# The gate and up stage of a hybrid decoder layer: token sums made ahead in spent rows, low halves shared by GpSimd and VectorE, a semaphore for each token factor, loads of the next stage spread

## The chip, the cores and the metric

The kernel runs on one core of a Trainium2 chip. Its metric is the device time of one execution in microseconds, taken as the median over runs. The core has TensorE (PE, matmuls into PSUM), VectorE (DVE), ScalarE (ACT), GpSimd (POOL) and SyncE (SP, which here only issues DMAs), each with an instruction stream of its own; they are ordered by semaphores alone.

## The reference

One decoder layer (DEPTH = 1, D_MODEL = 1024, all float32) for a prompt of 2048 tokens and 8 sample tokens: a mixer of three head groups, cross-attention, and a gated feed-forward part. The change touches the last of them, with D_FF = 2816 = 22 x 128:

```python
hn = rms_norm(x, P['g_pre_ffn'][l])
gate, ffn_buf = causal_conv(hn @ P['w_gate'][l], ffn_buf, P['ffn_conv_w'][l])
x = x + rms_norm((jax.nn.silu(gate) * (hn @ P['w_up'][l])) @ P['w_down'][l], P['g_post_ffn'][l])
```

`causal_conv` is a depthwise convolution over time of width 3. What is computed does not change.

## The kernel before

**Seven products in place of eight.** `stage_ffn_up` computes gate and up for 128 output columns at a time (one of FT = 22 column tiles) over a span of tokens. Halves.SPANS has three spans of 2 x 344, 2 x 344 and 2 x 340 tokens. Tokens are split in two halves, the contraction (1024) in two halves of 4 x 128, and the output into gate and up: a 2 x 2 x 2 block product, done with seven products (ORDER = 7) of sums of blocks, as Strassen and Winograd have it. Each product has a stationary factor from the weights (a quarter, or a sum of quarters that an earlier stage wrote to the scratch tensor `w_sum`) and a moving factor from the tokens: factors 0, 1 and 6 are quarters of the normalised tokens `hn`, and 3, 2, 5, 4 are differences (3 = a - b, 2 from 3, 5 from 2, 4 on its own). The seven results are joined on VectorE.

**Two halves of every number.** TensorE multiplies rounded float32 (fp32r), so each factor x is split: the high half is ScalarE's rounded copy (ACTIVATE Copy), the low half is x minus it, a subtraction of VectorE or GpSimd. `split_matmul` (L149) issues hi x hi, hi x lo and lo x hi: 3 x 4 = 12 matmuls of 344 columns for a product, 84 for a unit, 66 units i = 22 p + f (p the span, f the column tile).

**Who does what in a unit.** The weights come in three groups (GROUPS: products 0 to 2, 3 to 4, 5 to 6), one SP load of 256 KB for each factor. ScalarE makes the high halves of all; GpSimd the low half of group 0 (`low`, L3096, 1536 columns), VectorE those of groups 1 and 2 (L3199, 1024 columns). VectorE joins the products (L3203; `joins_6_2` needs products 2 and 1, `joins_7_5` 4 and 3, `join_4` 5, `join_3` 6), convolves the gate (`conv`, L3259 and L3261) and multiplies it with up one unit later (`mul`, L3271) after ScalarE's SiLU. SP stores it (`store`, L3030), and ahead of each store it issues the loads of the next units (`load_1`, `load_0`), behind it `load_2`.

**Opening a span.** The token factors of a span are made around the change of span. `v` (sums, f32) and `v_lo` (low halves) are the same memory (`sb_twin`), so a factor's sum can be written only when TensorE has finished with the low half of the span before. VectorE makes the four sums (`moving_sum`, L3243) and low halves 0, 1 and 6 (`moving_low`, L3237); GpSimd makes low halves 3, 2, 4, 5 (L3101), after its weights; ScalarE the high halves (L3142). One counter per engine tells TensorE which are ready (`c_vdve`, `c_vpool`). The order of each engine is written out by hand: `closes(i)` marks the last unit of a span, `opens(i)` the first.

**The next stage.** `DownFirst` holds the first data of `stage_ffn_down` in the rows of `hn`, which are free once the last span's factors are split. At unit 46 (UNITS - FT + 2) SP waits for that and calls `F.begin`, which issues 8 loads at once: ten column tiles of `w_down` in four DMAs, two of activations, the rest of the weights, and one of the residual.

## Time and profile before

| | us |
|---|---|
| median of 3 runs | 4096.99 |
| lowest and highest run | 4073.64, 4099.48 |
| the profiled execution | 4100.84 |
| its span on the core | 4098.6 |

The stage runs from about 2587 to 3551 us of the span. Its first matmul starts at 2599.56. Of the 40 slices of the page it covers about ten. The page's costliest groups are this stage's matmuls, three groups of 1848 with 596 us each; 73.4 us of TensorE's idle time stand ahead of them. GpSimd's weight halves (66, 255.1 us) and VectorE's multiplication (66, 222.7 us, 3374 ns each) follow.

How to read it: a row of a timeline gives the start in us from the span's start, the duration, the engine, the line of the kernel, the operation, output and inputs, and in brackets the time for which the engine had been idle before it and what released it. Rows of the same kind that follow one another are merged (x2, x4), and their duration is that of all. The granted clock is 1.0 at 2.4 GHz and 0.5 at 1.2 GHz.

### The profile page before, as it was taken

The numbers are of one execution on the slowest core, as the hardware profiler recorded it, in microseconds if no ns is written. First come the engines' busy times: TensorE is split into PE (matmuls) and PEld (weight loads), VectorE is DVE, ScalarE is ACT, GpSimd is POOL, SyncE is SP. The second block draws the span as 40 slices with busy tenths as digits, with TensorE's granted clock in tenths as the row PEclk, the third lists the DMA queues.
The fourth block names the chain that finished last, engine by engine and source line by source line (L and its number), as shares of the span: only waits on it lengthen the run. The fifth ranks groups of instructions, "written<-read, shape, count | busy, mean of one in ns | idle before, by whom it ended". The sixth has DMA issues, their size and how long they took to land. (4 is left out here: it accounts for less than half of the span.)

```text
span 4098.6 us, 55854 instructions
## 1 busy us (share of the span) xinstructions
PE 3707.4 (90%) x20703; PEld 3151.2 (77%) x20703; DVE 2532.9 (62%) x3916; ACT 1843.7 (45%) x3073; POOL 752.7 (18%) x438
## 2 busy tenths in 40 slices
PE   8999999696888888689889999699899889899999
PEld 7889999444777777578745556599899889777777
DVE  3235441596888888788547653688888979721111
ACT  5531222586989989555422232333333323411111
POOL 0012221001434434100013100323332322100000
PEclk9999999766999999889999999899999999999999
DMA  3255656601011111321144321354345465422222
GB/s 117 93 183 148 185 183 200 152 9 44 28 50 34 36 42 39 94 79 33 58 166 122 127 93 41 112 167 163 129 163 172 141 213 172 160 73 88 83 73 66
DMA packets 273772, 444.12 MB, mean 108 GB/s; under 512 B 35404, under 2 KB 168196, under 8 KB 263404
## 3 DMA queue, kind: packets, MB, share of 16 engines
q1 hardware_dynamic: 267740, 394.76, 29.7%
q0 software_dynamic: 3456, 46.14, 4.4%
q8 instruction: 145, 2.38, 0.2%
q14 instruction: 95, 0.78, 0.1%
q10 hardware_dynamic: 2336, 0.07, 0.0%
HBM read 338.14 MB, written 149.61 MB: 119 GB/s over the span
## 5 line engine op out<-in xcount | busy, mean ns | idle before, releaser
L156 PE MATMUL fu_p_m<-fu_v_hi,fu_w_hi 128*128 128x344 f32 (+1 forms) x1848 | 596.1, 323 | 73.4 <-POOL fu_v_lo L3101 33.1
L156 PE MATMUL fu_p_m<-fu_v_hi,fu_w_lo 128*128 128x344 f32 (+1 forms) x1848 | 596.5, 323 | 0.0
L156 PE MATMUL fu_p_m<-fu_v_lo,fu_w_hi 128*128 128x344 f32 (+1 forms) x1848 | 595.7, 322 | 0.0
L1833 ACT ACTIVATE sn_junk<-sc_score,sl_nfb 128x768 bf16<-128x768 f32 (+11 forms) x384 | 551.0, 1437 | 4.3 <-DVE sl_nfb L1813 4.1
L3096 POOL TENSOR_TENSOR fu_w_lo<-fu_w,fu_w_hi 128x1536 fp32r<-128x1536 f32 x66 | 255.1, 3865 | 897.2 <-ACT fu_w_hi L3121 897.2
L156 PEld LDWEIGHTS fu_p_m<-fu_v_hi,fu_w_hi 128*128 128x128 f32 x1848 | 352.4, 191 | 76.9 <-POOL fu_v_lo L3101 33.9
L156 PEld LDWEIGHTS fu_p_m<-fu_v_lo,fu_w_hi 128*128 128x128 f32 x1848 | 352.5, 191 | 0.0
L156 PEld LDWEIGHTS fu_p_m<-fu_v_hi,fu_w_lo 128*128 128x128 f32 x1848 | 352.3, 191 | 0.0
L156 PE MATMUL fp_p_o<-fp_hn_hi,h_w_hi 128*128 128x412 f32 (+1 forms) x840 | 295.9, 352 | 14.1 <-DVE h_hn_lo L464 8.8
L156 PE MATMUL fp_p_o<-fp_hn_hi,h_w_lo 128*128 128x412 f32 (+1 forms) x840 | 294.6, 351 | 0.0
L156 PE MATMUL fp_p_o<-h_hn_lo,h_w_hi 128*128 128x412 f32 (+1 forms) x840 | 294.2, 350 | 0.0
L3420 PE MATMUL fd_p_o<-fd_w_hi,fd_a_hi 128*128 128x512 f32 x680 | 271.9, 400 | 20.0 <-DVE all_hn_lo L3493 20.0
L2714 PE MATMUL mc_p_mix<-wt_w_out,mc_mix 128*128 128x512 f32 x544 | 254.3, 608 | 24.6 <-DMA wt_w_out<-in_w_out 9.6
L3422 PE MATMUL fd_p_o<-fd_w_hi,all_hn_lo 128*128 128x512 f32 x680 | 265.2, 390 | 0.0
L3132 ACT ACTIVATE fu_w_hi<-fu_w 128x1024 fp32r<-128x1024 f32 x66 | 70.0, 1061 | 359.2 <-DMA fu_w<-scratch_w_sum 294.5
L3271 DVE TENSOR_TENSOR fu_acc<-fu_acc,fu_up 128x688 f32<-128x688 f32 (+1 forms) x66 | 222.7, 3374 | 0.9 <-ACT fu_acc L3166 0.9
L434 ACT ACTIVATE fp_raw<-fp_p_o 128x412 f32<-128x412 f32 (+1 forms) x105 | 53.8, 513 | 365.5 <-PE fp_p_o L156 284.3
L2714 PEld LDWEIGHTS mc_p_mix<-wt_w_out,mc_mix 128*128 128x128 f32 x544 | 99.1, 193 | 135.2 <-issue 127.1
L3203 DVE TENSOR_TENSOR fu_raw<-fu_p_m,fu_raw 128x344 f32<-128x344 f32 (+1 forms) x264 | 128.7, 508 | 89.7 <-PE fu_p_m L156 87.5
L156 PEld LDWEIGHTS fp_p_o<-fp_hn_hi,h_w_hi 128*128 128x128 f32 x840 | 159.0, 189 | 14.7 <-issue 8.9
L3479 DVE TENSOR_TENSOR all_hn_lo<-all_hn,fd_a_hi 128x1280 fp32r<-128x1280 f32 x34 | 50.7, 1492 | 191.0 <-ACT fd_a_hi L3441 191.0
L3420 PEld LDWEIGHTS fd_p_o<-fd_w_hi,fd_a_hi 128*128 128x128 f32 x680 | 128.2, 189 | 50.2 <-issue 24.1
(501 smaller groups left out, 8408.4 us busy)
## 6 DMA issues: line engine op xcount, KB each, us to landing
fu_w<-scratch_w_sum SPq DMA_DIRECT2D x264, 256.0 KB, 3.1
fu_w<-in_w_quarter SPq DMA_DIRECT2D x198, 256.0 KB, 3.6
scratch_w_sum<-in_w_quarter POOLq DMA_DIRECT2D x6, 5632.0 KB, 36.7
all_hn<-scratch_act SPq DMA_DIRECT2D x34, 640.0 KB, 4.6
scratch_act<-fu_acc SPq DMA_DIRECT2D x44, 344.0 KB, 2.5
scratch_conv<-fp_acc SPq DMA_DIRECT2D x14, 1028.0 KB, 6.5
scratch_halves<-fp_acc_lo SPq DMA_DIRECT2D x14, 1024.0 KB, 7.6
scratch_w_sum<-scratch_w_sum POOLq DMA_DIRECT2D x2, 5632.0 KB, 21.1
```

The costliest lines, as they stand in the source:

```text
L156: last = pe.matmul(out, a, b, start=k == 0, stop=k == n - 1)
L434: act.activation(raw[:, i.u, 3 + at:3 + at + n], ps[:, c, 0:n], ACT.Copy).then_inc(c_raw, 1)
L1833: act.activation(self.junk[0:p, j % 2, 0:w], src, ACT.Sign, bias=self.nfb[0:p, n:n + 1].bitcast(F32), accum_out=self.cnt[0:p, n:n + 1]).th ...
L2714: last = pe.matmul(p_mix[:, c], mix[:, t % 2, k], wo[:, k, bass.ts(c, CHUNK)], start=k == 0, stop=k == KT - 1)
L3096: pool.tensor_tensor(low_of(0), factors(i, 0), high_of(0).bitcast(F32), ALU.subtract).then_inc(c_lo[0], 1)
L3132: act.activation(high_of(2), factors(i, 2), ACT.Copy).then_inc(c_hi[2], 1)
L3203: dve.tensor_tensor(dst, a, b, op).then_inc(c_ed, 1)
L3271: dve.tensor_tensor(acc[:, 0:m], acc[:, 0:m], up[:, 0:m], ALU.mult).then_inc(c_mul, 1)
L3420: pe.matmul(ps[:, t % 2, c], a_hi[:, j % RING, i], w_hi[u][:, i, n], start=f == 0, stop=False)
L3422: last = pe.matmul(ps[:, t % 2, c], a_lo[:, j % RING, i], w_hi[u][:, i, n], start=False, stop=False)
L3479: dve.tensor_tensor(a_lo[:, j % RING], a32[:, j % RING], a_hi[:, j % RING].bitcast(F32), ALU.subtract).then_inc(c_alo, 1)
```

## The change

- The sums of a span p > 0 are made ahead: by GpSimd, in units 4, 6, 8 and 10 of span p - 1, and written to the rows of `hn` of that span, all of whose factors are split by then (`SLOT`, `moving`).
- In the first span VectorE makes three sums, GpSimd sum 4, and they stay in `v`; the order around that opening is written out anew. The first unit's weights of group 0 are loaded, rounded and split one factor at a time (`c_w_one`, `high_first`, `low_first`), the low halves by VectorE.
- Low halves of the tokens: in the first span GpSimd 3, 4 and VectorE 0, 1, 2, 5, 6; in the others GpSimd 2, 3, 5 and VectorE 0, 1, 4, 6.
- Each factor has its own semaphores for sum, high half and low half (`c_vsum`, `c_vhi`, `c_vlo`), in place of one per engine.
- VectorE's wait for `c_extra` (the convolution's coefficients) moves from the top of its stream to the first `conv`. ScalarE's wait for `c_zero` moves behind its first copies.
- `F.begin` issues one load in each of units 46 to 59 instead of eight in unit 46; the ten column tiles of `w_down` come one at a time.

```diff
+        PLAIN = {0: (0, 0), 1: (1, 0), 6: (1, 1)}
+        SLOT = {3: (0, 0), 2: (0, 1), 5: (1, 0), 4: (1, 1)}
...
+        def moving(p, o):
+            n = Halves.SPANS[p][1]
+            if o in PLAIN:
+                return quarter(p, *PLAIN[o])
+            if p:
+                return quarter(p - 1, *SLOT[o])[:, :, 0:n]
+            return val[:, o, :, 0:n]
+
+        def moving_sum(eng, p, o):
...
+            eng.tensor_tensor(moving(p, o), a, b, ALU.subtract).then_inc(c_vsum[o], 1)
+
+        def moving_low(eng, p, o):
...
+            eng.wait_ge(c_vhi[o], p + 1)
...
+            eng.tensor_tensor(v_lo[:, o, :, 0:n], moving(p, o), v_hi[:, o, :, 0:n].bitcast(F32),
+                              ALU.subtract).then_inc(c_vlo[o], 1)
...
                     if i == UNITS - FT + 2:
-                        sp.wait_ge(c_vdve, 3 * len(Halves.SPANS))
-                        sp.wait_ge(c_vpool, 4 * len(Halves.SPANS))
-                        F.begin(sp, A)
+                        for o in range(O):
+                            sp.wait_ge(c_vlo[o], len(Halves.SPANS))
+                    if i >= UNITS - FT + 2:
+                        F.begin(sp, A, i - (UNITS - FT + 2))
                     if i:
                         store(i - 1)
...
+                moving_sum(pool, 0, 4)
+                moving_low(pool, 0, 3)
+                moving_low(pool, 0, 4)
+                for i in range(1, UNITS):
+                    p, f, u = unit(i)
                     low(i)
                     if opens(i):
...
+                        moving_low(pool, p, 2)
+                        moving_low(pool, p, 3)
+                        moving_low(pool, p, 5)
+                    if p < LAST and f in (4, 6, 8, 10):
+                        if f == 4:
+                            for o in range(O):
+                                pool.wait_ge(c_vlo[o], p + 1)
+                        moving_sum(pool, p + 1, {4: 3, 6: 2, 8: 5, 10: 4}[f])
...
-                dve.wait_ge(c_extra, 16)
...
+                moving_sum(dve, 0, 3)
+                moving_sum(dve, 0, 2)
+                moving_low(dve, 0, 0)
+                low_first(0)
+                moving_low(dve, 0, 1)
+                low_first(1)
+                moving_sum(dve, 0, 5)
+                moving_low(dve, 0, 2)
+                low_first(2)
+                low(0, 1)
+                moving_low(dve, 0, 5)
...
                     if closes(i):
-                        moving_low(p, 0, 0, 0)
-                        moving_low(p, 1, 1, 0)
...
+                        moving_low(dve, p, 0)
+                        moving_low(dve, p, 1)
+                    joins_7_5(i)
+                    join_4(i)
                     if i + 1 < UNITS:
                         low(i + 1, 1)
                     if closes(i):
-                        n = Halves.SPANS[p][1]
-                        dve.wait_ge(c_tsum, 4 * p + 1)
-                        moving_sum(p, 2, quarter(p, 1, 1), val[:, 3, :, 0:n])
...
+                        moving_low(dve, p, 4)
+                    join_3(i)
+                    if i == 0:
+                        dve.wait_ge(c_extra, 16)
+                    conv(i)
...
-    def begin(self, sp, A):
+    def begin(self, sp, A, n):
+
+        if n == 0:
+            self.load_a(sp, A, 0)
+        elif n <= self.H:
+            self.load_w(sp, A, n - 1)
...
```

How it moves instructions, at three places. VectorE around the second opening, from the multiplication of unit 20 to the convolution of unit 21, before:

```order
L3271 TENSOR_TENSOR fu_acc<-fu_acc,fu_up 128x688
L3237 TENSOR_TENSOR fu_v_lo<-all_hn,fu_v_hi 128x1376 x2
L3203 TENSOR_TENSOR fu_u<-fu_raw,fu_p_m 128x344
L3203 TENSOR_TENSOR fu_up<-fu_p_m,fu_u 128x344
L3203 TENSOR_TENSOR fu_raw<-fu_p_m,fu_raw 128x344
L3243 TENSOR_TENSOR fu_v<-all_hn 128x1376
L3203 TENSOR_TENSOR fu_up<-fu_p_m,fu_u 128x344
L3199 TENSOR_TENSOR fu_w_lo<-fu_w,fu_w_hi 128x1024
L3243 TENSOR_TENSOR fu_v<-all_hn,fu_v 128x1376 x2
L3203 TENSOR_TENSOR fu_raw<-fu_p_m,fu_raw 128x344
L3243 TENSOR_TENSOR fu_v<-all_hn 128x1376
L3259 TENSOR_SCALAR fu_acc<-fu_raw,fu_extra 128x688
```

and now:

```order
L3290 TENSOR_TENSOR fu_acc<-fu_acc,fu_up 128x688
L3017 TENSOR_TENSOR fu_v_lo<-all_hn,fu_v_hi 128x1376 x2
L3233 TENSOR_TENSOR fu_u<-fu_raw,fu_p_m 128x344
L3233 TENSOR_TENSOR fu_up<-fu_p_m,fu_u 128x344
L3233 TENSOR_TENSOR fu_raw<-fu_p_m,fu_raw 128x344
L3233 TENSOR_TENSOR fu_up<-fu_p_m,fu_u 128x344
L3229 TENSOR_TENSOR fu_w_lo<-fu_w,fu_w_hi 128x1024
L3017 TENSOR_TENSOR fu_v_lo<-all_hn,fu_v_hi 128x1376
L3233 TENSOR_TENSOR fu_raw<-fu_p_m,fu_raw 128x344
L3278 TENSOR_SCALAR fu_acc<-fu_raw,fu_extra 128x688
```

The four sums (L3243) are gone, and a third low half (factor 4) stands behind the weights. GpSimd over the first span and the second opening, before:

```order
L3096 TENSOR_TENSOR fu_w_lo<-fu_w,fu_w_hi 128x1536
L3101 TENSOR_TENSOR fu_v_lo<-fu_v,fu_v_hi 128x1376 x4
L3096 TENSOR_TENSOR fu_w_lo<-fu_w,fu_w_hi 128x1536 x22
L3101 TENSOR_TENSOR fu_v_lo<-fu_v,fu_v_hi 128x1376 x4
L3096 TENSOR_TENSOR fu_w_lo<-fu_w,fu_w_hi 128x1536 x22
```

and now:

```order
L3008 TENSOR_TENSOR fu_v<-all_hn 128x1376
L3017 TENSOR_TENSOR fu_v_lo<-fu_v,fu_v_hi 128x1376 x2
L3115 TENSOR_TENSOR fu_w_lo<-fu_w,fu_w_hi 128x1536 x4
L3008 TENSOR_TENSOR all_hn<-all_hn 128x4x344
L3115 TENSOR_TENSOR fu_w_lo<-fu_w,fu_w_hi 128x1536 x2
L3008 TENSOR_TENSOR all_hn<-all_hn 128x4x344
L3115 TENSOR_TENSOR fu_w_lo<-fu_w,fu_w_hi 128x1536 x2
L3008 TENSOR_TENSOR all_hn<-all_hn 128x4x344
L3115 TENSOR_TENSOR fu_w_lo<-fu_w,fu_w_hi 128x1536 x2
L3008 TENSOR_TENSOR all_hn<-all_hn 128x4x344
L3115 TENSOR_TENSOR fu_w_lo<-fu_w,fu_w_hi 128x1536 x12
L3017 TENSOR_TENSOR fu_v_lo<-all_hn,fu_v_hi 128x1376 x3
```

Its four sums (L3008, on `all_hn`) stand singly between weight subtractions, and three low halves instead of four at the opening. VectorE at the first opening now:

```order
L3225 MEMSET fu_raw 128x2x2
L3008 TENSOR_TENSOR fu_v<-all_hn 128x1376
L3008 TENSOR_TENSOR fu_v<-all_hn,fu_v 128x1376
L3017 TENSOR_TENSOR fu_v_lo<-all_hn,fu_v_hi 128x1376
L3294 TENSOR_TENSOR fu_w_lo<-fu_w,fu_w_hi 128x512
L3017 TENSOR_TENSOR fu_v_lo<-all_hn,fu_v_hi 128x1376
L3294 TENSOR_TENSOR fu_w_lo<-fu_w,fu_w_hi 128x512
L3008 TENSOR_TENSOR fu_v<-all_hn,fu_v 128x1376
L3017 TENSOR_TENSOR fu_v_lo<-fu_v,fu_v_hi 128x1376
L3294 TENSOR_TENSOR fu_w_lo<-fu_w,fu_w_hi 128x512
L3229 TENSOR_TENSOR fu_w_lo<-fu_w,fu_w_hi 128x1024
L3017 TENSOR_TENSOR fu_v_lo<-fu_v,fu_v_hi 128x1376
```

The sums 3, 2 and 5 stand ahead of the low halves that need them, and the weights of group 0 (L3294) are VectorE's in this one unit.

## Rows read from the trace of the kernel before

**Rows 1.** The page's first part: busy us (share of the span) xinstructions.

```profile
PE 3707.4 (90%) x20703; PEld 3151.2 (77%) x20703; DVE 2532.9 (62%) x3916; ACT 1843.7 (45%) x3073; POOL 752.7 (18%) x438
```

**Rows 2.** Timeline of VectorE: start us, us, line op, [idle before <-releaser]; joins of five units.

```profile
2793.16 0.94 DVE L3203 TENSOR_TENSOR fu_raw<-fu_p_m,fu_raw 128x344 f32<-128x344 f32 x2 [1.15 <-PE fu_p_m L156]
...
3274.90 0.93 DVE L3203 TENSOR_TENSOR fu_raw<-fu_p_m,fu_raw 128x340 f32<-128x340 f32 x2 [0.62 <-PE fu_p_m L156]
...
3316.89 0.93 DVE L3203 TENSOR_TENSOR fu_raw<-fu_p_m,fu_raw 128x340 f32<-128x340 f32 x2 [2.17 <-PE fu_p_m L156]
...
3408.31 0.93 DVE L3203 TENSOR_TENSOR fu_raw<-fu_p_m,fu_raw 128x340 f32<-128x340 f32 x2 [0.62 <-PE fu_p_m L156]
...
3421.37 0.93 DVE L3203 TENSOR_TENSOR fu_raw<-fu_p_m,fu_raw 128x340 f32<-128x340 f32 x2 [0.54 <-PE fu_p_m L156]
```

**Rows 3.** Timeline of TensorE, only rows after gaps; the third opening repeats the second.

```profile
2614.08 0.66 PE L156 MATMUL fu_p_m<-fu_v_hi,fu_w_hi 128*128 128x344 f32 x1 [8.48 <-POOL fu_v_lo L3101]
...
2626.17 0.42 PE L156 MATMUL fu_p_m<-fu_v_hi,fu_w_hi 128*128 128x344 f32 x1 [2.62 <-DVE fu_v_lo L3237]
...
2923.34 0.66 PE L156 MATMUL fu_p_m<-fu_v_hi,fu_w_hi 128*128 128x344 f32 x1 [12.38 <-POOL fu_v_lo L3101]
...
2933.17 0.42 PE L156 MATMUL fu_p_m<-fu_v_hi,fu_w_hi 128*128 128x344 f32 x1 [1.66 <-DVE fu_w_lo L3199]
...
2938.72 0.66 PE L156 MATMUL fu_p_m<-fu_v_hi,fu_w_hi 128*128 128x344 f32 x1 [3.39 <-DVE fu_v_lo L3237]
...
3304.38 0.65 PE L156 MATMUL fu_p_m<-fu_v_hi,fu_w_hi 128*128 128x340 f32 x1 [12.80 <-DVE fu_w_lo L3199]
```

**Rows 4.** Timeline of VectorE around the second opening.

```profile
2899.18 0.94 DVE L3203 TENSOR_TENSOR fu_raw<-fu_p_m,fu_raw 128x344 f32<-128x344 f32 x2 [2.24 <-PE fu_p_m L156]
...
2901.17 4.18 DVE L3271 TENSOR_TENSOR fu_acc<-fu_acc,fu_up 128x688 f32<-128x688 f32 x1
...
2905.27 3.08 DVE L3237 TENSOR_TENSOR fu_v_lo<-all_hn,fu_v_hi 128x1376 fp32r<-128x1376 f32 x2
...
2909.67 1.58 DVE L3243 TENSOR_TENSOR fu_v<-all_hn 128x1376 f32<-128x1376 f32 x1
...
2916.28 4.05 DVE L3243 TENSOR_TENSOR fu_v<-all_hn 128x1376 f32<-128x1376 f32 x1
...
2948.12 0.94 DVE L3203 TENSOR_TENSOR fu_raw<-fu_p_m,fu_raw 128x344 f32<-128x344 f32 x2 [2.60 <-PE fu_p_m L156]
```

**Rows 5.** Timeline of GpSimd around the second opening.

```profile
2900.79 3.82 POOL L3096 TENSOR_TENSOR fu_w_lo<-fu_w,fu_w_hi 128x1536 fp32r<-128x1536 f32 x1 [8.63 <-ACT fu_w_hi L3121]
...
2914.39 16.01 POOL L3101 TENSOR_TENSOR fu_v_lo<-fu_v,fu_v_hi 128x1376 fp32r<-128x1376 f32 x4 [9.78 <-DVE fu_v L3243]
```

**Rows 6.** GpSimd by line: duration ns min/median/max, first and last start.

```profile
L3101 POOL TENSOR_TENSOR fu_v_lo<-fu_v,fu_v_hi x12: 3124/4090/4495, 2605.1 to 3240.4; 128x1376 fp32r<-128x1376 f32 x8, 128x1360 fp32r<-128x1360 f32 x4
L3096 POOL TENSOR_TENSOR fu_w_lo<-fu_w,fu_w_hi x66: 3421/3875/4652, 2593.8 to 3527.6; 128x1536 fp32r<-128x1536 f32 x66
L645 POOL TENSOR_TENSOR all_hn<-all_hn,mc_rbc x4: 3214/3220/3227, 2187.1 to 2282.2; 128x1024 f32<-128x1024 f32 x4
```

**Rows 7.** TensorE, PEld, VectorE, ScalarE, GpSimd busy, then clock, DMA share, GB/s.

```profile
2923.30:2933.20 9.90, 8.20 (x37) 7.91 (x37) 9.83 (x7) 3.13 (x4) 7.10 (x2) 0.75 0.00 0
...
3291.00:3304.30 13.30, 0.58 (x4) 0.31 (x2) 4.77 (x10) 3.40 (x6) 0.00 (x0) 0.60 0.91 327
```

**Rows 8.** Timelines of VectorE, ScalarE and SP's queue; late loads and a store.

```profile
2597.82 3.09 DVE L3237 TENSOR_TENSOR fu_v_lo<-all_hn,fu_v_hi 128x1376 fp32r<-128x1376 f32 x2 [10.10 <-DMA fu_extra<-in_ffn_extra]
...
3300.72 1.06 ACT L3132 ACTIVATE fu_w_hi<-fu_w 128x1024 fp32r<-128x1024 f32 x1 [21.04 <-DMA fu_w<-scratch_w_sum]
...
3419.48 1.06 ACT L3132 ACTIVATE fu_w_hi<-fu_w 128x1024 fp32r<-128x1024 f32 x1 [6.39 <-DMA fu_w<-scratch_w_sum]
...
3406.15 0.43 SPq L3008 DMA_DIRECT2D fu_w<-scratch_w_sum  x1
...
3414.49 0.33 SPq L3030 DMA_DIRECT2D scratch_act<-fu_acc  x1
```

More of the change, by code:

```diff
@@ L2960, in stage_ffn_up @@
         LAST = len(Halves.SPANS) - 1
+        FIRST = Halves.GROUPS[0][1]
         UNITS = len(Halves.SPANS) * FT
@@ L2972, in stage_ffn_up @@
         ps = [s.ps(f"m{o}", [P, CHUNK]) for o in range(O)]
+        c_w_one = s.sems("w_one", FIRST)
         c_w0, c_w1, c_w2 = s.sems("w0", 2), s.sem("w1"), s.sem("w2")
@@ L2983, in stage_ffn_up @@
         closes = lambda i: (i + 1) % FT == 0 and i + 1 < UNITS
-        vhi_at = {o: n for n, o in enumerate((0, 1, 3, 2, 5, 4, 6))}
+        done_0 = lambda i: i + FIRST
+        PLAIN = {0: (0, 0), 1: (1, 0), 6: (1, 1)}
+        SLOT = {3: (0, 0), 2: (0, 1), 5: (1, 0), 4: (1, 1)}
         def quarter(p, k, half):
             return hn[:, k * HK:(k + 1) * HK, Halves.tokens(p, half)]
+        def moving(p, o):
[6 more added lines that the diff above has]
+        def moving_sum(eng, p, o):
+            a, b = {3: (quarter(p, 0, 1), quarter(p, 0, 0)), 2: (quarter(p, 1, 1), moving(p, 3)),
+                    5: (quarter(p, 1, 0), moving(p, 2)), 4: (quarter(p, 1, 1), quarter(p, 0, 1))}[o]
+            if o == 2:
+                eng.wait_ge(c_vsum[3], p + 1)
+            if o == 5:
+                eng.wait_ge(c_vsum[2], p + 1)
+            eng.tensor_tensor(moving(p, o), a, b, ALU.subtract).then_inc(c_vsum[o], 1)
+        def moving_low(eng, p, o):
+            n = Halves.SPANS[p][1]
+            eng.wait_ge(c_vhi[o], p + 1)
+            if o == 2 and p == 0:
+                eng.wait_ge(c_vsum[5], 1)
+            if o == 3 and p == 0:
+                eng.wait_ge(c_vsum[2], 1)
+            eng.tensor_tensor(v_lo[:, o, :, 0:n], moving(p, o), v_hi[:, o, :, 0:n].bitcast(F32),
+                              ALU.subtract).then_inc(c_vlo[o], 1)
         def factors(i, g):
@@ L3007, in load @@
                         name, which = Halves.SOURCE[o]
-                        sp.dma_start(factors(i, g)[:, o - at], A[name][which, i % FT]).then_inc(sem, 16)
+                        sp.dma_start(factors(i, g)[:, o - at], A[name][which, i % FT]).then_inc(sem or c_w_one[o], 16)
                 def load_0(i):
                     if i < UNITS:
-                        wait(sp, c_lo[0], i - 1)
+                        if i >= 2:
+                            sp.wait_ge(c_lo[0], done_0(i - 2))
                         load(i, 0, c_w0[i % 2])
@@ L3032, in _ @@
                 sp.wait_ge(c_sum, 16 * sum(len(v) for v in Halves.SUM_STEPS.values()))
-                load_0(0)
+                load(0, 0, None)
                 load_1(0)
@@ L3136, in moving_high @@
                     wait(act, c_prod, O * (p * FT - 1) + o + 1)
-                    if o in (0, 1, 6):
-                        src = quarter(p, *((0, 0), (1, 0), None, None, None, None, (1, 1))[o])
-                    else:
-                        act.wait_ge(c_tsum, 4 * p + {3: 1, 2: 2, 5: 3, 4: 4}[o])
-                        src = val[:, o, :, 0:n]
-                    act.activation(v_hi[:, o, :, 0:n], src, ACT.Copy).then_inc(c_vhi, 1)
+                    if o not in PLAIN:
+                        act.wait_ge(c_vsum[o], p + 1)
+                    act.activation(v_hi[:, o, :, 0:n], moving(p, o), ACT.Copy).then_inc(c_vhi[o], 1)
                 def first(i):
@@ L3166, in silu @@
                     act.activation(acc[:, 0:m], acc[:, 0:m], ACT.Silu).then_inc(c_act, 1)
+                moving_high(0, 0)
+                high_first(0)
+                moving_high(0, 1)
+                high_first(1)
+                moving_high(0, 2)
+                high_first(2)
+                moving_high(0, 3)
+                high_1(0)
+                moving_high(0, 4)
+                moving_high(0, 5)
+                moving_high(0, 6)
                 act.wait_ge(c_zero, 1)
-                for i in range(-1, UNITS):
+                for i in range(UNITS):
                     p = (i + 1) // FT
-                    if i >= 0:
-                        high_2(i)
-                        carry_in(i)
-                        first(i)
-                        if opens(i):
-                            moving_high(i // FT, 6)
+                    high_2(i)
+                    if opens(i) and i:
+                        moving_high(i // FT, 6)
+                    carry_in(i)
+                    first(i)
                     if closes(i):
@@ L3371, in stage_ffn_down @@
         c_mm, c_s, c_v, c_eps = s.sem("mm"), s.sem("s"), s.sem("v"), s.sem("eps")
-        group_of = {f: g for g, (lo, hi) in enumerate(groups) for f in range(lo, hi)}
         N = 2 * NT
```

130 lines of the change are left out of this document (45 added, 85 removed).

## The prediction, made before the changed kernel ran

> **What bounds the kernel now.** I read the page's first part first: TensorE is busy for 90% of the span [rows 1], so only time in which it stands still, or runs at the lower clock, can be won. The stage that the change touches issues 66 units (3 token spans of 22 column tiles) of 7 products of 12 matmuls. Undisturbed, a unit takes 13.25 us in the first two spans (VectorE's first pair of joins, which waits for TensorE's third product, starts at 2793.16 and, eight units later, at 2899.18) and 13.06 us in the last (3408.31 and 3421.37) [rows 2, 4]; a product is a seventh of it, 1.89 us.
>
> Next the timeline of TensorE, searched for gaps over 0.3 us: they stand at the three openings of a span and at one place two units into the last span [rows 3]. What each costs in full, lower clock included, comes from the joins. Second opening: joins at 2899.18 and, two units later, at 2948.12, so 48.94 - 26.50 = 22.4 us lost [rows 4], of which 12.38 + 1.66 + 3.39 = 17.4 us are gaps [rows 3]. The other 5 us are the clock: in the 9.9 us behind the 12.38 us gap its mean is 0.75 [rows 7], a mix of 1.2 and 2.4 GHz. The third opening repeats it. Last span: joins at 3274.90 and 3316.89, two units apart, so 41.99 - 26.12 = 15.9 us lost around one gap of 12.80 us [rows 2, 3].
>
> Why an opening takes so long shows in the timelines of VectorE and GpSimd [rows 4, 5]. The sums are made late, each high half after its sum, the low half after that. And **two-input work of the two engines does not overlap**: VectorE's multiplication starts at 2901.17 beside GpSimd's subtraction (2900.79 to 2904.61) and takes 4.18 us, though the lone sum at 2909.67, twice as many elements, takes 1.58 us; the same sum at 2916.28 takes 4.05 us beside GpSimd's low halves; those four take 16.01 us, though one can take 3.12 us [rows 4, 5, 6]. The ends fit turns: an instruction that waits gets the next turn, however soon the other engine has another one ready. Joins read PSUM and are not held. So an opening ends when all the turns ahead of the last low half have been taken.
>
> **The change, part by part.** A turn is 3.1 us for GpSimd on a token factor and 3.4 us on its weights (the shortest of 66), 1.55 us for VectorE on a token factor, 1.15 us on 1024 and 0.6 us on 512 weight columns, 0.8 us for the multiplication [rows 4 to 6]; the shorter ones are in proportion to their elements.
>
> *Second and third opening.* VectorE loses four sums there; GpSimd makes them in units 4, 6, 8 and 10 of the span before. VectorE gains the low half of factor 4; GpSimd keeps three (2, 3, 5). On the clock of the trace: the multiplication still ends at 2905.35, for it waits for GpSimd's weights as before. But GpSimd now has a low half ready and takes the turn, to 2908.45. VectorE's low half 0 ends at 2910.0 (today at about 2906.8, half way through the pair at 2905.27, so product 0 starts 3 us **later**), GpSimd's factor 3 at 2913.1, VectorE's low half 1 at 2914.6, GpSimd's factor 5 at 2917.7 with the joins beside it, the weights for products 3 and 4 at 2918.8, low half 4 at 2920.4, one join and the convolution (about 2.9 us) at 2923.3, two joins 2924.2, weights 2925.4, multiplication 2926.2, GpSimd's next weights 2929.6, low half 6 at 2931.1. Product 6 of the first unit is the last that waits: 2931.1 instead of 2938.72 [rows 3], **7.6 us earlier**, 15.2 us at the two. Were all six products ahead of it at half speed (3.8 us), they would end at 2933.5; I don't take that, since today only part of such a stretch is slow. What is slow behind product 6 stays as it is (it follows a gap of 3.39 us today, of 2 to 4 us then).
>
> *First opening.* Today VectorE waits 10.10 us, until 2597.82, for a small load that only the convolution needs [rows 8]; that wait moves to the convolution, so VectorE starts at 2587.7: sum 3, GpSimd's sum 4 and sum 2 in turns to 2593.9; low half 0 and 512 weight columns 2596.0 (product 0); low half 1 2597.5; GpSimd's factor 3 2600.6; weights 2601.2 (product 1); GpSimd's factor 4 2604.3; sum 5 2605.9; low half 2 and weights 2608.0: product 2, today at 2614.08. At half speed it ends at 2611.8; two joins and weights 2613.9, GpSimd's weights 2617.3, low half 6 2618.8. Product 6 starts there against 2626.17 [rows 3]: **7.3 us**. The first weights, now awaited one by one, are no later than today, when they are in before 2597.82 too.
>
> *Loads of the down projection.* Today a batch of 8, some 8 MB, stands ahead of a store and of the next weights on SP's queue; ScalarE waits 21.04 us for weights queued behind it, at a DMA share of 0.91 [rows 7, 8]. Now one load of 0.5 to 1 MB goes out in each of 14 units, behind the weight loads and some 8 us ahead of the next store (in a unit of today the last weight load is issued at 3406.15, the store at 3414.49) [rows 8]. All **15.9 us** go.
>
> *Costed at nothing.* GpSimd's eight early sums: each takes its turn behind the multiplication and holds VectorE's next weights, due 1.9 us later, for 1.2 us. VectorE is idle 1.15 to 2.60 us ahead of the joins there [rows 2, 4], which hides it. Were a sum to take 4.3 us, the delay would be 2.4 us, and still no wait of TensorE, which uses those weights half a unit later. ScalarE's wait for the memset goes; it hid nothing.
>
> **The unknown size** is GpSimd on strided rows: its token halves read a packed tile today, then rows of the normalised tokens. From below: no change, 3.1 us. From above: its operation on such rows with a spread operand, 3.22 us for 1024 columns [rows 6], so 4.3 us for 1376. That adds 3 x 1.2 us to each later opening and 1.2 us to the first, 8.4 us. I take the lower end, as rows of 344 are nearer to the packed form than a spread operand is. On the other side, if the last low half got its turn ahead of GpSimd's weights, 3.4 us more would go at each opening.
>
> **Sum.** 7.3 + 15.2 + 15.9 = 38.4 us (30 to 49). The profiled execution took 4100.84 us (span 4098.6), the median of three runs is 4096.99, 3.9 us less. Off the median: **4058 us**, 0.94% less. About 1% is what a measurement of this kernel can tell from no change, so the forecast lies just within.
>
> **Rivals.**
> 1. *More than forecast, about 4046 us.* The last low halves get their turns first (10 us), and 2 to 3 of the 5 us of low clock go with the long gap. For it: the gaps become shorter. Against: the number of turns is fixed, only their order is open. Chance 0.20.
> 2. *The openings stay as they are, about 4081 us.* GpSimd's turns of 4.3 us take 3.6 us of the 7.6, and two more stretches of low clock, at 5 us for three gaps today some 1.7 us each, take the rest; only the loads' 15.9 us remain. For it: product 0 starts later, and one long gap becomes several. Against: VectorE's four sums do leave the opening. The Trainium skill (Perfetto Trace Analysis, Optimizing Scalar/DVE Operations) warns that moving work between VectorE and GpSimd might not help, since they share an SBUF port; by that rule the openings would give nothing. Chance 0.13.
> 3. *Slower: about 4140 us.* The 14 spread loads delay the second group of weights in each unit. ScalarE takes it up when it lands (3419.48, after 6.39 us of waiting) and needs 1.06 us, VectorE 1.2 us, and product 5 wants it two products after the joins at 3421.37, at 3425.1 [rows 2, 8]: 3.4 us to spare. A delay of x per unit costs 14 (x - 3.4) us. It bites from 3.4 us on, cancels the 38.4 us at x = 6.1 us, and gives 4140 us at 9.2 us. Against: half a MB lasts 1.6 us at the batch's 327 GB/s [rows 7], and the queue has 8 us for it. Chance 0.05.
> 4. *The forecast:* 0.62.
>
> **Chances and range.** Faster by over 1% needs 41 us: rival 1 and a third of the forecast's chance, 0.41. Within 1%: the rest of it and rival 2, 0.54. Slower by over 1%: 0.05. The range runs from 4036 us (rival 1, less 10 us since single runs of today reach 23 us under their median) to 4082 us (rival 2).
>
> **What would show it.** Gone: the gap of 12.80 us before weights in the last span, and the 8 us gap of the first opening. At each later opening three to five gaps of 0.5 to 4 us in place of one of 12 us, and 15 us lost over two units instead of 22.4. GpSimd's low halves 3.1 to 4.7 us each. Wrong would be: product 0 of a later opening on time (then the turns go otherwise), early sums over 4.3 us, or any TensorE wait for weights in units 46 to 60.

## The result, and the profile after

The changed kernel takes **4057.5 us** (median of five executions, 4023.1 to 4060.8) against 4097.4 us; the ratio is 0.989, 95% interval 0.985 to 0.994. The profiled execution took 4060.83 us, its span is 4059.0. 4058 us was forecast.

The whole time is a poor ruler here (last section), so the traces are read by a shorter one: the **stage length**, from the last TensorE group of the stage in front (eight matmuls) to the first matmul of the down stage. Timeline of TensorE, rows after gaps: start us, us, line op, out<-in, xcount, [idle before <-releaser]; before first, then after.

```profile
2583.26 1.97 PE L2721 MATMUL mc_p_t<-cs_masks,mc_ho 128*128 128x128 f32 x8 [6.00 <-DVE mc_ho L2512]
...
3566.26 0.76 PE L3420 MATMUL fd_p_o<-fd_w_hi,fd_a_hi 128*128 128x512 f32 x1 [20.01 <-DVE all_hn_lo L3493]
```

```profile
2584.35 1.97 PE L2721 MATMUL mc_p_t<-cs_masks,mc_ho 128*128 128x128 f32 x8 [6.01 <-DVE mc_ho L2512]
...
2597.02 0.65 PE L156 MATMUL fu_p_m<-fu_v_hi,fu_w_hi 128*128 128x344 f32 x1 [10.71 <-DVE fu_w_lo L3294]
2602.07 0.66 PE L156 MATMUL fu_p_m<-fu_v_hi,fu_w_hi 128*128 128x344 f32 x1 [1.24 <-DVE fu_w_lo L3294]
...
2618.87 0.39 PE L156 MATMUL fu_p_m<-fu_v_hi,fu_w_hi 128*128 128x344 f32 x1 [0.67 <-DVE fu_v_lo L3017]
...
2899.64 0.43 PE L156 MATMUL fu_p_m<-fu_v_hi,fu_w_hi 128*128 128x344 f32 x1 [0.32 <-POOL fu_w_lo L3115]
...
2916.92 0.51 PE L156 MATMUL fu_p_m<-fu_v_hi,fu_w_hi 128*128 128x344 f32 x1 [4.70 <-DVE fu_w_lo L3229]
2922.52 0.40 PE L156 MATMUL fu_p_m<-fu_v_hi,fu_w_hi 128*128 128x344 f32 x1 [1.93 <-issue]
...
3207.69 0.62 PE L156 MATMUL fu_p_m<-fu_v_hi,fu_w_hi 128*128 128x340 f32 x1 [3.19 <-issue]
...
3228.13 0.62 PE L156 MATMUL fu_p_m<-fu_v_hi,fu_w_hi 128*128 128x340 f32 x1 [3.44 <-issue]
...
3525.71 0.76 PE L3452 MATMUL fd_p_o<-fd_w_hi,fd_a_hi 128*128 128x512 f32 x1 [19.87 <-DVE all_hn_lo L3525]
```

The stage lasted 3566.26 - 2583.26 = 983.0 us and now lasts 941.4, **41.6 us less**. The last product that waits at each opening is product 6 in both kernels, so it cuts the gain into pieces (us from the stage's start; before from [rows 3] and, for the third opening, a gap at 3252.44):

| piece | before | after | gained in it | forecast |
|---|---|---|---|---|
| first opening, to its product 6 | 42.9 | 34.5 | 8.4 | 7.3 |
| to product 6 of the second | 355.5 | 338.2 | 8.9 | 7.6 |
| to product 6 of the third | 669.2 | 643.8 | 8.1 | 7.6 |
| to the down stage (the batch of loads) | 983.0 | 941.4 | 16.2 | 15.9 |
| sum | | | 41.6 | 38.4 |

The gap of 12.80 us [rows 3] is gone, and no other of over 0.3 us follows the third opening. Each later opening has several gaps, 9.4 and 10.0 us in all, where there were 17.4 and 17.2.

How the second opening runs now, VectorE first, then GpSimd (start us, us):

```profile
2891.85 0.94 DVE L3233 TENSOR_TENSOR fu_raw<-fu_p_m,fu_raw 128x344 f32<-128x344 f32 x2 [1.16 <-PE fu_p_m L156]
...
2893.84 0.87 DVE L3290 TENSOR_TENSOR fu_acc<-fu_acc,fu_up 128x688 f32<-128x688 f32 x1
2894.62 6.41 DVE L3017 TENSOR_TENSOR fu_v_lo<-all_hn,fu_v_hi 128x1376 fp32r<-128x1376 f32 x2
...
2910.02 2.92 DVE L3278 TENSOR_SCALAR fu_acc<-fu_raw,fu_extra 128x688 f32<-128x688 f32 x1
...
2931.96 0.94 DVE L3233 TENSOR_TENSOR fu_raw<-fu_p_m,fu_raw 128x344 f32<-128x344 f32 x2 [3.61 <-PE fu_p_m L156]
```

```profile
2894.91 4.68 POOL L3115 TENSOR_TENSOR fu_w_lo<-fu_w,fu_w_hi 128x1536 fp32r<-128x1536 f32 x1 [10.87 <-ACT fu_w_hi L3139]
2899.53 13.04 POOL L3017 TENSOR_TENSOR fu_v_lo<-all_hn,fu_v_hi 128x1376 fp32r<-128x1376 f32 x3
```

Between the joins lie two units: 40.1 us, 13.6 of them lost where 22.4 were [rows 4]. The multiplication takes 0.87 us here, not 4.18 [rows 4]: it is done before GpSimd asks for a turn. Two low halves of VectorE then last 6.41 us instead of 3.1, because GpSimd's weights (2894.91) come between. In the third opening the multiplication comes second again (4.19 us at 3199.02). Which engine asks first follows ScalarE's copy of GpSimd's weights. It starts 1.50 us behind VectorE's pair of joins (2891.85) in the second opening, and 0.04 us behind it (3197.03) in the third:

```profile
2893.35 1.47 ACT L3139 ACTIVATE fu_w_hi<-fu_w 128x1536 fp32r<-128x1536 f32 x1
...
3197.07 1.48 ACT L3139 ACTIVATE fu_w_hi<-fu_w 128x1536 fp32r<-128x1536 f32 x1
```

All seven kernels with this order ahead of the openings (the changed one, 2, 3, 4, 6, 8, 11) agree: 1.4 to 1.7 us and a multiplication of 0.86 or 0.87 us in the second opening, 0.04 or 0.05 us and 4.16 to 4.20 us in the third. In the second opening ScalarE had waited 5.3 to 5.5 us for a weight load shortly before; in the third it had not. That this load decides it was not tested.

### The profile page after: what moved, and what is told of

It is laid out like the page before. It is cut to its first block and busy times, and to the rows that moved or that the text cites. A ratio compares the mean times of both kernels' runs of the same rounds, so it can differ in the third digit from the quotient of the medians.

```text
span 4059.0 us, 56000 instructions
## 1 busy us (share of the span) xinstructions
PE 3711.2 (91%) x20703; PEld 3149.5 (78%) x20703; DVE 2530.0 (62%) x3914; ACT 1842.8 (45%) x3075; POOL 765.0 (19%) x442
## 5 line engine op out<-in xcount | busy, mean ns | idle before, releaser
L156 PEld LDWEIGHTS fu_p_m<-fu_v_hi,fu_w_hi 128*128 128x128 f32 x1848 | 350.7, 190 | 39.3 <-DVE fu_w_lo L3294 16.2
L156 PE MATMUL fp_p_o<-fp_hn_hi,h_w_hi 128*128 128x412 f32 (+1 forms) x840 | 295.6, 352 | 13.5 <-DVE h_hn_lo L464 8.8
L3229 DVE TENSOR_TENSOR fu_w_lo<-fu_w,fu_w_hi 128x1024 fp32r<-128x1024 f32 x132 | 173.0, 1311 | 0.0
```

The costliest lines, as they stand in the source:

```text
L156: last = pe.matmul(out, a, b, start=k == 0, stop=k == n - 1)
L3229: dve.tensor_tensor(low_of(g), factors(i, g), high_of(g).bitcast(F32), ALU.subtract).then_inc(c_lo[g], 1)
```

## The experiments

Stage lengths of all kernels, from one profile each; in every profile 532.1 to 533.3 us follow it. Two things move by up to 1 us without an edit to them: product 6 of the first opening starts 34.4 to 34.6 us into the stage in five of the kernels whose first opening is the changed kernel's, but at 35.2 in kernel 7 and 35.4 in kernels 3 and 4, and the stretch behind the third opening lasts 312.7 to 313.8 us where it holds the batch of loads. Differences under 1 us (6, 10, 11) tell nothing. The medians come from several chips.

| kernel | stage, us | against | median, us (executions) |
|---|---|---|---|
| before | 983.0 | | 4097.4 (5) |
| changed | 941.4 | before: -41.6 | 4057.5 (5) |
| 1 before + spread loads | 966.2 | before: -16.8 | 4081.2 (11) |
| 2 changed, loads in one batch | 957.1 | changed: +15.7 | 4069.9 (10) |
| 3 changed, later low halves on VectorE | 939.6 | changed: -1.7 | 4042.6 (4) |
| 4 changed, early sums made twice | 950.9 | changed: +9.6 | 4040.6 (8) |
| 5 before + small load awaited later | 977.7 | before: -5.3 | 4092.5 (8) |
| 6 changed, loads in batches of 1 to 4 | 941.9 | changed: +0.5 | 4037.5 (2) |
| 7 changed, reordered | 927.9 | changed: -13.5 | 4042.9 (6) |
| 8 changed, sums made late | 960.2 | changed: +18.8 | 4074.9 (8) |
| 9 = 7, first opening's low halves on VectorE | 925.3 | 7: -2.6 | 4031.9 (4) |
| 10 = 9, and its sum 4 | 925.1 | 9: -0.2 | 4012.2 (4) |
| 11 changed, again | 941.6 | changed: +0.2 | 4035.8 (4) |

### 1 and 2: the two halves of the change apart

```diff
 # 1: the kernel before
-                        F.begin(sp, A)
+                    if i >= UNITS - FT + 2:
+                        F.begin(sp, A, i - (UNITS - FT + 2))
 # 2: the changed kernel, at unit 46
-                    if i >= UNITS - FT + 2:
-                        F.begin(sp, A, i - (UNITS - FT + 2))
+                        for n in range(14):
+                            F.begin(sp, A, n)
```

> The kernel before with nothing changed but the loads of the down projection: one in each of units 46 to 59 instead of eight in unit 46. Theory (the batch alone makes the loss in the last span, and single loads fit between the weight loads and the next store): the joins of units 46 and 48 stand 26.1 us apart instead of 41.99, no gap over 0.3 us in the last span behind its opening, the execution 15.9 us shorter, 4081 us against 4097; the three openings unchanged (22.4 us lost at the second). Rival (the spread loads cost a little in each of 14 units): shorter by less than 13 us, with gaps of 0.3 to 1 us before products 5 in units 46 to 59.

> The changed kernel with the loads of the down projection issued all together in unit 46, as fourteen DMAs of the same 8 MB. Theory (the parts are independent and add up): 16 us longer than the changed kernel, 24 us shorter than before, one gap of 12 to 13 us two units into the last span. Rival (the openings' gain depends on the spread loads, for instance through the store queue): the openings change too, or the sum of the two single gains is off from the whole by more than 5 us.

Measured: 4081.2 us (eleven executions) and 4069.9 us (ten); stages 16.8 us under before and 15.7 over the changed kernel. The batch brings back the gap before weights, here the one of TensorE in kernel 2:

```profile
3275.09 0.65 PE L156 MATMUL fu_p_m<-fu_v_hi,fu_w_hi 128*128 128x340 f32 x1 [13.78 <-DVE fu_w_lo L3229]
```

The loads are worth 16 to 17 us and the openings 25.9; together 42.7 against 41.6 measured for both. They add to within about 1 us, and neither hides the other.

### 3: the low halves of the later openings on VectorE alone

```diff
-                    if opens(i):
-                        moving_low(pool, p, 2)
-                        moving_low(pool, p, 3)
-                        moving_low(pool, p, 5)
 # VectorE: + moving_low(dve, p, 2) behind p, 1; + p, 3 ahead of and p, 5 behind p, 4
```

> The changed kernel with the low halves of factors 2, 3 and 5 at the second and third opening made by VectorE instead of GpSimd, in the places where TensorE next needs them. Theory of turns (two-input work of the two engines never overlaps, so an opening ends when all turns are taken, 3.1 us for one on GpSimd and 1.55 us for the same on VectorE): product 6 of the opening's first unit starts 3 x 1.55 = 4.7 us earlier at each, so 9 us off the execution; 9 us lost over the two units instead of 13.6 and 14.0. Rival (GpSimd relieves VectorE by working beside it): 3 x 1.55 = 4.7 us later at each, 18 us lost, the execution 9 us longer. The memory page's rule of an exclusive port stands with the first.

Measured: 1.7 us less, a miss: of what was expected one fifth came. Read to product 6 of each opening, the two later openings gained 1.9 and 1.3 us, a third of the expected 9; 0.9 us were lost at the first opening, which the edit does not touch, and 0.6 behind the third. VectorE did six low halves in 7.91 + 4.59 us, yet TensorE still waited 3.89 us, and for something else. TensorE, then VectorE, of kernel 3:

```profile
2888.29 0.42 PE L156 MATMUL fu_p_m<-fu_v_hi,fu_w_hi 128*128 128x344 f32 x1 [3.89 <-DVE fu_w_lo L3225]
```

```profile
2878.69 4.59 DVE L3017 TENSOR_TENSOR fu_v_lo<-all_hn,fu_v_hi 128x1376 fp32r<-128x1376 f32 x3
...
2884.35 1.90 DVE L3276 SCALAR_TENSOR_TENSOR fu_acc<-fu_raw,fu_extra,fu_acc 128x688 f32<-128x688 f32 x2
2886.17 0.93 DVE L3229 TENSOR_TENSOR fu_raw<-fu_p_m,fu_raw 128x344 f32<-128x344 f32 x2
2887.02 1.21 DVE L3225 TENSOR_TENSOR fu_w_lo<-fu_w,fu_w_hi 128x1024 fp32r<-128x1024 f32 x1
```

The last piece of weights (1.21 us of work) stood behind a join, the convolution and two joins of the next unit. So who makes the low halves mattered less than what stands in VectorE's queue ahead of the awaited instruction. That gave kernel 7.

### 4 and 8: what the early sums cost, and what they are worth

```diff
 # 4: in moving_sum, for p > 0, the same sum once more in front
+                eng.tensor_tensor(moving(p, o), a, b, ALU.subtract).then_inc(c_twice[o], 1)
+                eng.wait_ge(c_twice[o], p)
 # 8: GpSimd's early sums go; VectorE makes them at the opening (behind waits for the last span's low halves)
+                        moving_sum(dve, p, 3)
+                        moving_sum(dve, p, 2)      # behind its low half 1
+                        moving_sum(dve, p, 5)
+                        moving_sum(dve, p, 4)      # ahead of its low half 4
```

> The changed kernel with each of GpSimd's eight early sums computed twice, one behind the other. Theory (VectorE's idle time ahead of its joins hides them): a second turn of 3.1 us is taken after VectorE's weight half, and holds the scalar multiplication of the convolution, 1 to 2.5 us more; the next joins start at most 1 us late, TensorE shows no gap over 0.3 us in units 4 to 11 of a span, the execution stays within 2 us. Rival (each early sum costs TensorE a part of its 3 us): gaps in those units, the execution 8 to 25 us longer.

> The changed kernel with the sums of the second and third span made by VectorE at the opening (3 and 2 behind low half 1, 5 and 4 ahead of low half 4), still in the spent rows. Theory of turns: four more turns of 1.55 us, 6.2 us more at each opening, and 1 to 3 us of waiting for GpSimd's turns between them: 20 to 23 us lost over the two units, as much as before the change, and 13 to 18 us more on the execution. Rival (where the sums are made matters little, the gain is from each factor's own semaphore): at most 3 us more at each opening.

One early sum per unit costs nothing, as forecast. GpSimd, then VectorE, of the changed kernel, the early sum of GpSimd's unit 6:

```profile
2685.19 3.80 POOL L3008 TENSOR_TENSOR all_hn<-all_hn 128x1376 f32<-128x1376 f32 x1
```

```profile
2687.70 2.37 DVE L3229 TENSOR_TENSOR fu_w_lo<-fu_w,fu_w_hi 128x1024 fp32r<-128x1024 f32 x1
```

VectorE's weights take 2.37 us instead of 1.22 there, and TensorE shows no gap between the first and second opening. Twice is another matter (kernel 4; GpSimd, VectorE, TensorE):

```profile
2652.80 3.79 POOL L3010 TENSOR_TENSOR all_hn<-all_hn 128x1376 f32<-128x1376 f32 x1
2656.67 4.04 POOL L3012 TENSOR_TENSOR all_hn<-all_hn 128x1376 f32<-128x1376 f32 x1
```

```profile
2655.31 2.37 DVE L3233 TENSOR_TENSOR fu_w_lo<-fu_w,fu_w_hi 128x1024 fp32r<-128x1024 f32 x1
...
2658.14 2.95 DVE L3282 TENSOR_SCALAR fu_acc<-fu_raw,fu_extra 128x688 f32<-128x688 f32 x1
```

```profile
2665.06 0.42 PE L156 MATMUL fu_p_m<-fu_v_hi,fu_w_hi 128*128 128x344 f32 x1 [0.72 <-DVE fu_w_lo L3233]
```

The second sum holds the convolution too (2.95 us instead of 0.58), and the stage is 9.6 us longer. Each of the eight gaps, of 0.62 to 0.74 us, stands ahead of product 5 of a unit with a doubled sum; from join to join that unit and the next are together 1.2 to 1.4 us longer, 10.5 us in all. The gaps are half of that; where TensorE loses the other half was not separated. The first opening adds 0.9 and the second takes 1.5 us less, neither with a doubled sum. That was a second miss: the cover was thought to be wider, and the recorded rival (8 to 25 us longer, with gaps) came true. The idle time of VectorE ahead of its joins hides one turn of GpSimd and not two. Made late (kernel 8), the sums cost 18.8 us over two openings, a little over what was expected; the gaps there grow from 9.4 and 10.0 to 15.6 and 15.1 us. So the early sums carry the whole gain of the two later openings, 17.0 us; the rest of the change there, a semaphore for each factor and the new division of the low halves, gives nothing without them: 312.9 and 315.4 us from product 6 to product 6, where it was 312.6 and 313.7 before.

### 5: the small load that only the convolution needs

```diff
-                dve.wait_ge(c_extra, 16)
                 for i in range(-1, UNITS):
...
+                        if i == 0:
+                            dve.wait_ge(c_extra, 16)
                         conv(i)
```

> The kernel before with nothing changed but VectorE's wait for the convolution's coefficients, moved from the top of its stream to the first convolution. Theory (of the first opening's gain the larger part is this wait, the rest is the order of the turns): product 2 starts about 21 us after the stage's first load instead of 26.5, product 6 about 33 us after it instead of 38.6; 5 us off the execution. Rival (the chain of GpSimd's low halves sets the first opening and the wait is hidden behind it): product 2 within 1 us of before.

5.3 us of the stage, but not all at the opening. VectorE's first low half starts 5.9 us into the stage, not 14.6, and the first three gaps of TensorE, 14.33, 8.48 and 2.62 us before, are 13.00, 4.94 and 2.22. Product 2 starts 4.2 us and product 6 4.3 us earlier (38.6 us into the stage, not 42.9), where 5.6 were expected; the other 1.1 us fell behind the third opening, which the edit does not touch. So 4.3 of the first opening's 8.4 us come from one moved wait; the whole execution, 4092.5 us against 4096.0, could not have told.

### 6: how small the batches must be

```diff
-                    if i >= UNITS - FT + 2:
-                        F.begin(sp, A, i - (UNITS - FT + 2))
+                    for n in {46: [0], 49: [1, 2], 52: [3, 4, 5],
+                              55: [6, 7, 8, 9], 59: [10, 11, 12, 13]}.get(i, []):
+                        F.begin(sp, A, n)
```

> The changed kernel with the fourteen loads of the down projection in batches of 1, 2, 3, 4 and 4, in units 46, 49, 52, 55 and 59. It measures from which size a batch delays TensorE. Theory (half a MB takes 1.3 to 1.6 us of all DMA engines, some 8 us stand free ahead of the next store, and 3.4 us more are to spare behind it): no gap for 1, 2 and 3, at most 2 us for 4. Rival (any batch delays the weights behind it by its own length, less 3.4 us): a gap of about 1 us at 3 and 3 us at 4.

Two executions took 4039.4 and 4035.7 us. The stage is 941.9 us, 0.5 us longer, and TensorE has no gap behind the third opening. The longest wait of ScalarE for weights in the last span stands behind the second batch of four, one unit after it:

```profile
3411.28 1.06 ACT L3154 ACTIVATE fu_w_hi<-fu_w 128x1024 fp32r<-128x1024 f32 x1 [8.03 <-DMA fu_w<-scratch_w_sum]
```

In the changed kernel it is 5.4 to 5.8 us in all units but one (6.29), so these four loads delay the weights by some 2.3 us (the first four, by 1.1), inside the 3.4 us that the prediction worked out as spare. Batches of up to four cost nothing that matters; fourteen at once cost 15.7 us.

### 7: VectorE's queue at a later opening in the order in which TensorE asks

```diff
 # the changed kernel; GpSimd's low halves at later openings go as in 3
+                    if closes(i):
+                        moving_low(dve, p, 0)
                     joins_6_2(i)
-                    low(i, 2)
+                    if not (opens(i) and i):
+                        low(i, 2)
+                    if closes(i):
+                        moving_low(dve, p, 1)
...
+                        moving_low(dve, p, 3)
                         moving_low(dve, p, 4)
+                        low(i + 1, 2)
+                        moving_low(dve, p, 5)
+                        moving_low(dve, p, 6)
                     join_3(i)
 # ScalarE: its high half of the next unit's first weights ahead of carry_out and silu
```

> A version meant to be faster: the changed kernel, with all low halves of the tokens at the second and third opening on VectorE, low half 0 ahead of the joins of the last unit, low half 1 ahead of the multiplication, the weights of group 2 and low halves 5 and 6 ahead of the convolution, and ScalarE's copy of GpSimd's weights for the unit after ahead of the SiLU. Theory of turns: the last waiting product starts about 5.7 us late by gaps instead of 9 to 10, 6 to 8 us lost over the two units instead of 14, so 12 to 16 us off the changed kernel: 4043 us against 4057. Rival (the order matters little, the number of turns all): no more than the three moved low halves give, 9 us. Second rival (low half 0 ahead of the joins delays them and the weights of product 5 of the unit before): a gap ahead of product 5 of units 21 and 43.

13.5 us of the stage, as expected; six executions have a median of 4042.9 us. All gaps of its later openings, ahead of products 3 and 5 (TensorE):

```profile
2905.68 0.39 PE L156 MATMUL fu_p_m<-fu_v_hi,fu_w_hi 128*128 128x344 f32 x1 [1.83 <-issue]
2913.08 0.39 PE L156 MATMUL fu_p_m<-fu_v_hi,fu_w_hi 128*128 128x344 f32 x1 [1.86 <-issue]
...
3203.21 0.39 PE L156 MATMUL fu_p_m<-fu_v_hi,fu_w_hi 128*128 128x340 f32 x1 [0.64 <-issue]
3210.57 0.40 PE L156 MATMUL fu_p_m<-fu_v_hi,fu_w_hi 128*128 128x340 f32 x1 [3.38 <-issue]
```

Two gaps each, 3.7 and 4.0 us, where kernel 3 has 8.6 and 8.3. There is none ahead of product 5 of units 21 and 43, where the second rival would have put one. The two engines do the same work as in kernel 3; 11.7 us come from order alone, VectorE's and, at one place, ScalarE's.

### 9 and 10: no sharing at the first opening either

```diff
 # 9: kernel 7, first opening
                 moving_sum(pool, 0, 4)
-                moving_low(pool, 0, 3)
-                moving_low(pool, 0, 4)
...
                 low(0, 1)
+                moving_low(dve, 0, 3)
+                moving_low(dve, 0, 4)
 # 10: also
-                moving_sum(pool, 0, 4)
                 moving_low(dve, 0, 3)
+                moving_sum(dve, 0, 4)
```

> From the reordered kernel, the two low halves that GpSimd still makes at the first opening (products 3 and 4) are made by VectorE; GpSimd keeps only the sum of product 4 there. Read by the stage's length, from the last mixing product in front of it to the first product of the down stage: 927.9 us in the reordered kernel, 941.4 in the changed one. Theory (VectorE and GpSimd take turns, so two-input work given to GpSimd makes VectorE's next instruction wait while it runs): in the first opening VectorE's weight half for product 1 takes 3.63 us instead of 0.68 and its sum of product 5 takes 4.51 instead of 1.59, together 5.87 us lost to GpSimd's two low halves, and done by VectorE itself they cost 2 x 1.58 = 3.16, later in the row. Products 1 and 2 then start without a wait for VectorE: the stage is 3 to 4.5 us shorter, near 924. Rival (the two engines really work beside each other and sharing is worth what GpSimd makes): VectorE gets 3.2 us more to do and the stage is 2 to 3 us longer, near 930.5.

> The same, and the sum of product 4 at the first opening is VectorE's too, so GpSimd makes nothing for the moving factors there (it keeps the early sums of the later openings). Theory of turns: VectorE's first sum takes 1.59 us instead of 4.49, the first product starts up to 1.3 us earlier (less if ScalarE's halves or the weights' loads are what it waits for), and the stage ends 0 to 1.3 us earlier than in the kernel beside it. Rival (real overlap): 1.5 us later.

> The changed kernel unaltered, for its time beside the two others on one chip. Its stage should again last 941.4 us within 1, whatever the whole execution takes; the whole execution should fall in either of two groups, near 4025 or near 4057 us, by the time at which the stage begins (near 2550 or near 2582 us). The two others should differ from it by 17 us, like against like.

The sign is that of turns; the size is a little under the forecast (2.6 us, not 3 to 4.5). GpSimd and VectorE at the first opening of the changed kernel:

```profile
2598.09 6.91 POOL L3017 TENSOR_TENSOR fu_v_lo<-fu_v,fu_v_hi 128x1376 fp32r<-128x1376 f32 x2 [6.29 <-ACT fu_v_hi L3161]
```

```profile
2598.39 3.63 DVE L3294 TENSOR_TENSOR fu_w_lo<-fu_w,fu_w_hi 128x512 fp32r<-128x512 f32 x1
2601.94 4.51 DVE L3008 TENSOR_TENSOR fu_v<-all_hn,fu_v 128x1376 f32<-128x1376 f32 x1
```

and VectorE in kernel 9, the same two operations and, later, its weights for product 5:

```profile
2596.09 0.68 DVE L3291 TENSOR_TENSOR fu_w_lo<-fu_w,fu_w_hi 128x512 fp32r<-128x512 f32 x1
2596.69 1.58 DVE L3008 TENSOR_TENSOR fu_v<-all_hn,fu_v 128x1376 f32<-128x1376 f32 x1
...
2606.99 3.63 DVE L3226 TENSOR_TENSOR fu_w_lo<-fu_w,fu_w_hi 128x1024 fp32r<-128x1024 f32 x1
```

Two low halves given to GpSimd cost VectorE 2.95 + 2.93 us of waiting; done by itself they cost 3.2 us. The gaps ahead of products 1, 2 and 6 (1.24, 3.20 and 1.48 us in kernel 7) are gone, and one of 3.28 us stands ahead of product 5: its weights take 3.63 us instead of 1.22, beside GpSimd's weights for the next unit (2605.06, 4.47 us). What is left of sharing costs there now.

Kernel 10 starts its first product 2.9 us earlier (9.8 us into the stage, not 12.7), more than forecast, and gives nearly all of it back. ScalarE, then VectorE, show why:

```profile
2567.60 2.59 ACT L3154 ACTIVATE fu_v_hi<-fu_v 128x1376 fp32r<-128x1376 f32 x2 [5.73 <-DVE fu_v L3008]
```

```profile
2565.98 1.58 DVE L3008 TENSOR_TENSOR fu_v<-all_hn 128x1376 f32<-128x1376 f32 x1
```

Sum 4 was put behind low half 3, and ScalarE waited 5.73 us for it, with the high halves of factors 4, 5 and 6 in its queue; four gaps follow, ahead of products 3 to 6 (0.56, 2.37, 1.40 and 1.05 us). A place for it that gives the 2.9 us was not tried. Kernel 11 gave 941.6 us again. Kernels 9, 10 and 11 on one chip, four executions each: 4031.9, **4012.2** and 4035.8 us against 4079.5 for the kernel before, ratios 0.986 (0.980 to 0.992), 0.984 (0.978 to 0.990) and 0.989 (0.984 to 0.995). Kernels 9 and 10 have the shortest stages, 57.7 and 57.9 us shorter than before and 16.1 and 16.2 shorter than the change's; the stage does not tell them apart. That kernel 10 has the lower median says little: three of its four executions fall into the earlier group of the last section, two of kernel 9's.

## Why the prediction was right

- **Loads, 15.9 us: right** (16.2 in the stage; 16.8 and 15.7 alone). Rival 3 did not come up: behind the third opening ScalarE waits 5.4 to 6.3 us for the second group of weights, where, in the kernel before, it waited 5.5 to 7.2 for such loads behind the batch (6.39 in [rows 8]), and kernel 6 shows that even 2.3 us more is free.
- **First opening, 7.3 us: 8.4.** About half is the moved wait (kernel 5: 4.3 us), the rest the new order. On the clock of the trace before, product 0 came at 2595.9 (forecast 2596.0), product 1 at 2601.0 (2601.2), product 2 at 2607.7 (2608.0) and product 6 at 2617.8 (2618.8).
- **Later openings, 7.6 us each: 8.9 and 8.1.** Here a step failed, the one named as a test: product 0 would be 3 us late because the multiplication waits for GpSimd's weights. In the second opening the multiplication came first and product 0 was on time (gap 0.32 us). In the third it came as forecast (gap 3.19 us). The end differs by 0.8 us only. The forecast took the order from [rows 4]; in the changed kernel ScalarE makes its copy 1.4 us later there, and the order of two turns hung on that. A second term was too small in the second opening: one join and the convolution were to take 2.9 us and took 5.4 (from 2909.49), for a turn of GpSimd held the tensor_scalar; in the third they took 3.1.
- **GpSimd on strided rows, 3.1 to 4.3 us, 3.1 taken: 3.09** (its first sum, 2588.70 in the changed kernel, which reads rows of `hn`). The early sums last 3.75 to 3.81 us each and three low halves 13.04, waits for VectorE's turns included.
- **The engines take turns:** shown by kernel 9. The Trainium skill (SBUF — State Buffer, Who interferes with whom) says that a VectorE instruction with two SBUF inputs contends with a GpSimd instruction that reads SBUF, and that the port pair they share is an exclusive lock; the 3.63 us for 0.68 us of work agrees.
- **Rival 2 (openings unchanged) fell:** 25.4 us came from them. The warning beside it, of the Trainium skill (Perfetto Trace Analysis, Optimizing Scalar/DVE Operations), holds for the low halves, where giving work back to VectorE gained 2.6 us in kernel 9 and 1.7 in kernel 3 (3.2 at its two openings), and not for the early sums, which run where VectorE is idle: 18.8 us in kernel 8. In these runs what decided was not the pair of engines but whether VectorE had work in its queue at that moment.
- **Rival 1 (more) had a grain:** the pieces beat the sum by 3.2 us, 2.9 of it in the openings. Its causes did not come: low half 6 still waited for GpSimd's weights (4.84 us at 2917.57), and at the later openings the gaps shrank by 8.1 and 7.2 us of the 8.9 and 8.1, so only 0.8 and 0.9 us, not 2 to 3, are left for a better clock (or waits under 0.3 us). At the first opening the gaps shrank by 9.9 us, and 1.5 of it was lost again between them.
- **The total.** 4058 against 4057.5 us is closer than the working deserves, and that is luck: the pieces were 3.2 us too small in sum, and the same kernel's median was 4035.8 us as kernel 11, beside 4079.5 for the kernel before. The spans of the two profiled executions differ by 39.6 us: the stage's 41.6 less 1.1 of a later start and 0.9 of a longer remainder. At 1.0 to 1.1% the change lies on the bound between the two likeliest outcomes, as forecast.

## What to carry to other kernels

GpSimd helps VectorE only where VectorE stands idle: move its two-input work ahead into such time, one turn per gap, and leave it with VectorE where that engine has a queue. When a wait remains after work was moved off, look at what stands in front of the awaited instruction in its own queue before moving more; here reordering gave 11.7 us and a different division of the work 1.7 (3.2 where it acts). Read a change of 1% by the length of the stage that it touches.
